# Mixture-of-experts layer: expert result rows through a DRAM scratch and an indirect gather in place of a permutation per job

## The chip, the cores and the metric

The kernel runs on one core of one Trainium2 chip. The metric is the device time of one execution in microseconds (us). TensorE is called PE in the rows, VectorE DVE, ScalarE ACT, GpSimd POOL and SyncE SP; SP issues the transfers of the weights.

## What is computed

Two layers over 256 context tokens and 256 latent tokens of width 1024, all float32. Layer 0 is attention and a dense SwiGLU, layer 1 a Mamba-2 scan and a mixture of experts; a final RMSNorm follows. The change lies in the mixture of experts, which runs on the 256 latent tokens alone:

```python
def _moe(x, router, w_gate, w_up, w_down):
    logits = (x @ router).astype(jnp.float32)
    top_v, top_i = lax.top_k(logits, TOP_K)              # TOP_K = 2
    top_w = jax.nn.softmax(top_v, axis=-1)
    gates = jnp.sum(jax.nn.one_hot(top_i, N_EXPERTS, dtype=jnp.float32) * top_w[..., None], axis=-2)
    gates = gates.astype(x.dtype)
    out = jnp.zeros_like(x)
    for e in range(N_EXPERTS):                           # N_EXPERTS = 8
        out = out + gates[..., e:e + 1] * _swiglu(x, w_gate[e], w_up[e], w_down[e])
    return out
```

`_swiglu` is `(silu(x @ w_gate) * (x @ w_up)) @ w_down` with a hidden width of 3584. Every token has exactly two experts.

## The kernel before

**Jobs.** The experts run as jobs of up to 128 tokens each. There are eight jobs, one for each expert, and up to three more (`EXTRA`) where an expert has over 128 tokens; the number of the last job is read from a table at run time. All jobs but the last run in a hardware loop (`Fori`, the call `job(j, True)`), the last one is written out behind it (`job(last_job, False)`). In the execution shown 336 halves of weights are loaded, 42 to a job, so eight jobs ran and seven of them in the loop.

**Weights.** Each matrix comes as halves of 1 MB (128 partitions x 2048 float32). A float32 product is made of three passes over rounded numbers: ACT rounds a half to `m_hi` (L1038), DVE takes the rest `m_lo` (L1696, in place of the raw half `m_raw`), and PE multiplies hi x hi, hi x lo and lo x hi (L2349, L2352, L2353). A half is so 12 products of 128x512. `m_raw`/`m_lo` is a ring of seven halves, `m_hi` a ring of six. SP loads a half (L587) once PE has released the one seven before it (`moe_free`). ACT and DVE work three halves ahead of PE (`LEAD = 3`) in program order. I number a job's halves v0 to v41.

**Order of a job.** The list `MSEQ` sets the order on PE, ACT and DVE alike. For each of seven hidden chunks cc there are G (gate, 2 halves), U (up, 2 halves), T (four transposes of the hidden chunk cc - 1) and D (down product of chunk cc - 2, 2 halves, into PSUM banks 6 and 7). Behind the first G and U stand four items C, and behind T of cc = 3 stands one item P. Near the end come X0 and X1, which fetch the tokens of the next job by a permutation product (L1871), then the last T, D5 and D6.

**Return of the rows.** At a job's end ACT copies the result of the down products to `ye_hi` (L1101) and DVE takes the rest `ye_lo` (L1799). P transposes the job's 0/1 placement matrix `permg` (L1808) on PE (L2403), and ACT copies it to `permT` (L1093). In the C items of the next job (`give_back`) PE multiplies `permT` with `ye_hi` and `ye_lo` (L2343, L2344), so that each result row stands at its token, and DVE multiplies it by the gate and adds it to `macc` (L1792). The first job's C items work on zeroes. The last job's rows are returned by four more `give_back` calls behind it: nine times four in all.

**PSUM.** The items U, T and C share a ring of three banks (`mv_bank`), G, X and P a ring of two (`ma_bank`). The third C item has the bank that U0 had two items before and so waits for DVE's product `hm` of chunk 0 (L1823).

```python
elif kind in "UT":
    pe.wait_ge(mv_free, m_v[it] - 2 + 3 + NMV * j)
...
if MSEQ[n_ + 1][0] == "C":
    pe.wait_ge(*((ma_full, m_a[it] + 3 + NMA * j) if kind == "G" else (mv_full, m_v[it] + 1 + NMV * j)))
    pe.sem_inc(moe_free, 1)
```

## Time and profile before

| what | value |
|---|---|
| time, median of 3 runs (lowest, highest) | 2177.17 us (2175.35, 2177.74) |
| the profiled execution: own time / span | 2177.15 us / 2175.3 us |
| PE / DVE / ACT / POOL busy, share of the span | 94% / 73% / 51% / 4% |
| mean granted TensorE clock, share of full | 0.975 |
| loads of `m_raw`: issues, size, median time to landing | 3 x 112, 1024 KB, 5.1 to 5.3 us |

"Busy" is the share of the whole span in which an engine ran something. PE's products overlap: each is shown with 0.39 us, though at the full clock the next begins 0.227 us after it, so durations of products must not be added and starts are read. A row of a timeline is: start, duration, engine, line, operation, output<-inputs, and in brackets the idle time ahead of it with what ended it.

### The profile page before, as it was taken

The page shows a single profiled execution, that of the slowest core. Times are in us where ns is not written, and L with a number is a line of the kernel's source. Part 1 is how long each engine was busy: PE and PEld are TensorE (multiplying, and loading weights), DVE is VectorE, ACT ScalarE, POOL GpSimd, SP SyncE. Part 2 cuts the span into 40 slices and gives each one's busy share as a digit, 9 for nine tenths or more (in the row PEclk, how much of TensorE's full clock was granted, in tenths as well). Part 3 has the DMA queues.
Part 4 walks back from the last instruction along what each step waited for, and adds up shares of the span by engine and source line. Part 5 has one row for each costly group of instructions (what it writes and reads, how often), then busy time and mean ns, then how long its engine had stood idle before and what let it go on. Part 6 is the DMA issues. An engine that isn't in the chain of part 4 may idle for free.

```text
span 2175.3 us, 27785 instructions
## 1 busy us (share of the span) xinstructions
PE 2053.6 (94%) x10176; PEld 1653.4 (76%) x10176; DVE 1591.7 (73%) x1551; ACT 1102.7 (51%) x1137; POOL 81.5 (4%) x55
## 2 busy tenths in 40 slices
PE   5999899999999799989979999999999999999996
PEld 4766678888888688839557878788787878878785
DVE  3674577666663676589258888888888888888886
ACT  4463422222222433413136777767777776777774
POOL 0001000000000100035000000000000000000000
PEclk8999999999999999998979999999999999999998
DMA  9363355444431133411239989899998999999893
GB/s 345 105 233 109 105 174 174 147 143 141 168 135 59 59 97 95 138 56 61 74 110 326 373 313 374 313 358 348 338 374 298 374 340 343 347 338 375 316 369 150
DMA packets 236154, 494.61 MB, mean 227 GB/s; under 512 B 10344, under 2 KB 51736, under 8 KB 236088
## 3 DMA queue, kind: packets, MB, share of 16 engines
q1 hardware_dynamic: 231960, 490.46, 63.2%
q0 software_dynamic: 896, 2.22, 0.3%
q10 hardware_dynamic: 3232, 1.03, 0.2%
q8 instruction: 44, 0.72, 0.1%
q14 instruction: 22, 0.18, 0.0%
HBM read 492.61 MB, written 1.06 MB: 227 GB/s over the span
## 4 chain that ended last, share of the span: by engine, by line
PE 63%; issue 24%; DVE 8%; ACT 3%; DMA 1%; POOL 1%; SPq 0%; DVEq 0%; ACTq 0%; PEldq 0%; POOLq 0%
PE PS L2349 13%; PE PS L2353 13%; PE PS L2352 13%; PE PS L1931 4%; PE PS L1933 4%; PE PS L1932 4%; PE PS L1871 3%; PE PS L2297 3%; ACT m_hi L1038 2%; PE PS L2396 1%; PE PS L2025 1%; DMA w_raw<-in_attn_w_qkv 1%; PE PS L2234 1%; PE PS L1884 1%; PE PS L2275 1%
## 5 line engine op out<-in xcount | busy, mean ns | idle before, releaser
L1696 DVE TENSOR_TENSOR m_lo<-m_raw,m_hi 128x2048 fp32r<-128x2048 f32 x336 | 751.7, 2287 | 155.3 <-ACT m_hi L1038 154.3
L1038 ACT ACTIVATE m_hi<-m_raw 128x2048 fp32r<-128x2048 f32 x336 | 619.9, 1907 | 52.9 <-DMA m_raw<-in_moe_w_gate 37.6
L2349 PE MATMUL PS<-m_hi,xe_hi 128*128 128x512 f32 x896 | 352.5, 393 | 9.9 <-DVE m_lo L1696 5.9
L2353 PE MATMUL PS<-m_hi,xe_lo 128*128 128x512 f32 x896 | 350.9, 392 | 0.0
L2352 PE MATMUL PS<-m_lo,xe_hi 128*128 128x512 f32 x896 | 350.8, 392 | 0.0
L2349 PEld LDWEIGHTS PS<-m_hi,xe_hi 128*128 128x128 f32 x896 | 169.6, 189 | 47.9 <-DVE m_lo L1696 8.8
L2353 PEld LDWEIGHTS PS<-m_hi,xe_lo 128*128 128x128 f32 x896 | 169.5, 189 | 35.7
L2352 PEld LDWEIGHTS PS<-m_lo,xe_hi 128*128 128x128 f32 x896 | 169.5, 189 | 35.0
L2349 PE MATMUL PS<-m_hi,hT_hi 128*128 128x512 f32 x448 | 179.2, 400 | 0.0
L1931 PE MATMUL PS<-a_hi,f_hi 128*128 128x512 f32 x448 | 175.3, 391 | 1.8 <-DVE a_lo L1380 1.8
L2353 PE MATMUL PS<-m_hi,hT_lo 128*128 128x512 f32 x448 | 174.9, 390 | 0.0
L2352 PE MATMUL PS<-m_lo,hT_hi 128*128 128x512 f32 x448 | 174.5, 389 | 0.0
L1933 PE MATMUL PS<-a_hi,f_lo 128*128 128x512 f32 x448 | 174.4, 389 | 0.0
L1932 PE MATMUL PS<-a_lo,f_hi 128*128 128x512 f32 x448 | 174.3, 389 | 0.0
L1375 DVE TENSOR_TENSOR f_lo<-f_raw,f_hi 128x2048 fp32r<-128x2048 f32 x42 | 96.0, 2289 | 75.1 <-ACT f_hi L870 75.1
L870 ACT ACTIVATE f_hi<-f_raw 128x2048 fp32r<-128x2048 f32 x42 | 80.0, 1910 | 109.5 <-DMA f_raw<-in_ffn_w_gate 69.2
L1091 ACT ACTIVATE modb<-PS 128x512 f32<-128x512 f32 x56 | 33.5, 599 | 163.6 <-PE PS L2353 163.5
L879 ACT ACTIVATE h_hi<-slab 128x512 fp32r<-128x512 f32 x28 | 17.7, 632 | 171.2 <-DVE slab L1395 171.2
L1408 DVE TENSOR_TENSOR slab<-slab,PS 128x512 f32<-128x512 f32 x112 | 74.0, 683 | 39.6 <-PE PS L1933 39.0
L1931 PEld LDWEIGHTS PS<-a_hi,f_hi 128*128 128x128 f32 x448 | 84.1, 188 | 21.2 <-issue 2.5
L2353 PEld LDWEIGHTS PS<-m_hi,hT_lo 128*128 128x128 f32 x448 | 84.1, 188 | 18.4
L1933 PEld LDWEIGHTS PS<-a_hi,f_lo 128*128 128x128 f32 x448 | 84.1, 188 | 17.6
(324 smaller groups left out, 3272.4 us busy)
## 6 DMA issues: line engine op xcount, KB each, us to landing
m_raw<-in_moe_w_gate SPq DMA_DIRECT2D x112, 1024.0 KB, 5.2
m_raw<-in_moe_w_up SPq DMA_DIRECT2D x112, 1024.0 KB, 5.3
m_raw<-in_moe_w_down SPq DMA_DIRECT2D x112, 1024.0 KB, 5.1
slab<-in_w_mod SPq DMA_DIRECT2D x19, 2048.0 KB, 9.8
s_raw<-in_ssd_w_in SPq DMA_DIRECT2D x20, 1024.0 KB, 5.3
f_raw<-in_ffn_w_gate SPq DMA_DIRECT2D x14, 1024.0 KB, 5.0
f_raw<-in_ffn_w_up SPq DMA_DIRECT2D x14, 1024.0 KB, 5.0
f_raw<-in_ffn_w_down SPq DMA_DIRECT2D x14, 1024.0 KB, 4.8
```

Of the source, the lines that this page charges most:

```text
L870: nc.scalar.activation(f_hi[:, slot, :], f_raw[:, slot, :], ACT.Copy).then_inc(fhi_ready, 1)
L1038: nc.scalar.activation(m_hi[:, v % HS_, :], m_raw[:, v % RS, :], ACT.Copy).then_inc(moe_hi, 1)
L1375: nc.vector.tensor_tensor(f_lo[:, slot, :], f_raw[:, slot, :], f_hi[:, slot, :].bitcast(F32), ALU.subtract)\
L1408: nc.vector.tensor_tensor(f, f, v_bank(g), ALU.add).then_inc(v_free, 1)
L1696: nc.vector.tensor_tensor(m_lo[:, v % RS, :], m_raw[:, v % RS, :], m_hi[:, v % HS_, :].bitcast(F32), ALU.subtract)\
L1871: last = nc.tensor.matmul(bank, a, b, start=(i == 0), stop=(i == len(pairs) - 1))
L1931: nc.tensor.matmul(bank, ah, bh, start=(start and i_ == 0), stop=False)
L1932: nc.tensor.matmul(bank, ah, bl, start=False, stop=False)
L1933: last = nc.tensor.matmul(bank, al, bh, start=False, stop=(stop and i_ == len(pairs) - 1))
L2349: ins = nc.tensor.matmul(bank, hi, w_hi, start=start, stop=False)
L2352: nc.tensor.matmul(bank, hi, w_lo, start=False, stop=False)
L2353: return nc.tensor.matmul(bank, lo, w_hi, start=False, stop=stop)
```

## The change

In every job but the last, ACT copies the result from PSUM to `y_out` (the place of `ye_hi`) and stores it, 128 rows of 4 KB, to the DRAM scratch `y_rows` at row 128j, by a transfer that ACT issues itself. Items C and P are gone, and the making of `permg` and `ye_lo` in all jobs but the last. In the last job DVE first works out, for each token, at which one or two rows of the scratch its results lie and with what gates (`find_rows`); POOL then gathers them by four indirect transfers into `macc` and `y_back` (that take up the first and the second row of each token), and DVE combines them behind the item D3 (`gather_gated`). The last job's own rows still go by the permutation; its placement matrix is transposed in X0. The scratch rows of the unused extra jobs are filled with numbers once, by POOL, ahead of the jobs. The ring of U and T has two banks now, that of G and X three.

```diff
@@ -415,26 +424,22 @@
         for cc in range(FC):
             MSEQ += [("G", cc), ("U", cc)]
-            if cc == 0:
-                MSEQ += [("C", i) for i in range(2 * LT)]
             if cc >= 1:
                 MSEQ.append(("T", cc - 1))
-            if cc == 3:
-                MSEQ.append(("P", 0))
             if cc >= 2:
                 MSEQ.append(("D", cc - 2))
...
-            return PS[:, m_v[it] % 3, :]
+            return PS[:, m_v[it] % 2, :]
...
-            return PS[:, 3 + m_a[it] % 2, :]
+            return PS[:, 2 + m_a[it] % 3, :]
@@ -668,13 +673,22 @@
-            pool.memset(macc, 0.0).then_inc(moe_zeroed, 1)
...
+            for j in range(NJ):
+                pool.memset(jobno[:, j:j + 1], float(j)).then_inc(jobno_ready, 1)
+            pool.sem_inc(yehi_ready, 2)
+            for m in range(EXTRA):
+                pool.dma_start(y_rows[(NE - 1 + m) * P:(NE + m) * P, :], const[:, 0:D]).then_inc(y_filled, 16)
...
+            pool.wait_ge(rowi_ready, 1)
+            pool.wait_ge(y_stored, 16 + 16 * last_job)
...
+            for tt in range(LT):
+                for c, dst in ((0, macc), (1, y_back)):
+                    pool.indirect_dma_start(dst[:, tt, :], None, y_rows[:, :],
+                                            bass.IndirectOffsetOnAxis(ap=rowi[:, c, tt:tt + 1], axis=0)).then_inc(y_fetched, 16)
@@ -1097,8 +1113,13 @@
                 act.wait_ge(down_full, 1 + j)
+                act.wait_ge(y_stored, 16 + 16 * j)
                 for hf in range(2):
-                    nc.scalar.activation(ye_hi[:, hf * N:hf * N + N], PS[:, 6 + hf, :], ACT.Copy).then_inc(yehi_ready, 1)
+                    nc.scalar.activation((y_out if more else ye_hi)[:, hf * N:hf * N + N], PS[:, 6 + hf, :], ACT.Copy)\
+                        .then_inc(yehi_ready, 1)
+                if more:
+                    act.wait_ge(yehi_ready, 4 + 2 * j)
+                    act.dma_start(y_rows[bass.ds(j * P, P), :], y_out).then_inc(y_stored, 16)
@@ -1803,12 +1823,47 @@
+            def find_rows():
...
+                step(nc.vector.tensor_scalar(here, rankj[:, :, :], 0.5, None, ALU.is_ge))
...
+                step(nc.vector.tensor_copy(rowi[:, :, :], rowf[:, 0, :, :]))
+                dve.sem_inc(rowi_ready, 1)
+
+            def gather_gated():
+
+                dve.wait_ge(y_fetched, 64)
+                for tt in range(LT):
+                    nc.vector.tensor_scalar(macc[:, tt, :], macc[:, tt, :], rowg[:, 0, tt:tt + 1], None, ALU.mult).then_inc(macc_ready, 1)
+                    dve.wait_ge(macc_ready, 2 * tt + 1)
+                    nc.vector.scalar_tensor_tensor(out=macc[:, tt, :], in0=y_back[:, tt, :], scalar=rowg[:, 1, tt:tt + 1],
+                                                   in1=macc[:, tt, :], op0=ALU.mult, op1=ALU.add).then_inc(macc_ready, 1)
+
             def job(j, more):
-                for tt in range(LT):
-                    nc.vector.tensor_scalar(permg[:, tt, :], iota1, rankj[:, tt, bass.ds(j, 1)], None, ALU.is_equal)\
-                        .then_inc(permg_ready, 1)
                 if more:
                     find_tokens(j + 1)
+                else:
+                    find_rows()
...
-                    elif kind == "C":
-                        give_back(cc, mv_bank(it), m_v[it] + 1 + NMV * j, j)
+                    elif it == ("D", 3) and not more:
+                        gather_gated()
...
-                rest_outputs(2 * j)
+                if not more:
+                    rest_outputs(2 * j)
@@ -2361,14 +2418,14 @@
                     elif kind in "UT":
-                        pe.wait_ge(mv_free, m_v[it] - 2 + 3 + NMV * j)
+                        pe.wait_ge(mv_free, m_v[it] - 1 + 3 + NMV * j)
...
-                        if MSEQ[n_ + 1][0] == "C":
-                            pe.wait_ge(*((ma_full, m_a[it] + 3 + NMA * j) if kind == "G" else (mv_full, m_v[it] + 1 + NMV * j)))
-                            pe.sem_inc(moe_free, 1)
...
                     elif kind == "D":
+                        if cc == 0:
+                            pe.wait_ge(yehi_ready, 2 + 2 * j)
...
-                    elif kind == "C":
-                        give_back(cc, mv_bank(it), m_v[it] - 2 + 3 + NMV * j, 2 + 2 * j)
```

On PE, in the loop of the jobs, this stands before between the last product of U0 and the first of G1; `xe` are the job's tokens, `PS` is PSUM:

```order
2396 L2353 MATMUL PS<-m_hi,xe_lo 128x512
2397 L2339 REGISTER_ALU
2398 L2340 ISA
2399 L2343 MATMUL PS<-ye_hi,permT 128x512
2400 L2344 MATMUL PS<-ye_lo,permT 128x512
...
2408 L2343 MATMUL PS<-ye_hi,permT 128x512
2409 L2344 MATMUL PS<-ye_lo,permT 128x512
2410 L2367 REGISTER_ALU
2411 L2379 REGISTER_ALU
2412 L2349 MATMUL PS<-m_hi,xe_hi 128x512
```

And this stands there now; the eight products of the C items and their waits are gone:

```order
2396 L2410 MATMUL PS<-m_hi,xe_lo 128x512
2397 L2424 REGISTER_ALU
2398 L2436 REGISTER_ALU
2399 L2406 MATMUL PS<-m_hi,xe_hi 128x512
2400 L2409 MATMUL PS<-m_lo,xe_hi 128x512
```

On ACT, the end of a job in the loop before, with the last rounding of a half ahead of it:

```order
475 L1038 ACTIVATE m_hi<-m_raw 128x2048
476 L1101 ACTIVATE ye_hi<-PS 128x512 x2
477 L1103 REGISTER_ALU
478 L1103 COMPARE_AND_BRANCH
```

And now (`H` at that place is `y_out`); the store stands ahead of the branch, so ahead of the next job's roundings v3 and v4:

```order
473 L1052 ACTIVATE m_hi<-m_raw 128x2048
474 L1116 ISA
475 L1118 ACTIVATE H<-PS 128x512 x2
476 L1121 ISA
477 L1122 ISA
478 L1122 DMA y_rows<-H 128x1024
479 L1124 REGISTER_ALU
480 L1124 COMPARE_AND_BRANCH
```

## Rows read from the trace of the kernel before

**Rows 1.** The page's slices: busy tenths of PE and of the DMA engines.
```profile
PE   5999899999999799989979999999999999999996
...
DMA  9363355444431133411239989899998999999893
```

**Rows 2.** Timeline of PE around the C items of the third job.
```profile
1404.91 0.39 PE L2353 MATMUL PS<-m_hi,xe_lo 128*128 128x512 f32 x1
1405.69 0.49 PE L2343 MATMUL PS<-ye_hi,permT 128*128 128x512 f32 x1 [0.38 <-PE PS L2353]
...
1408.44 0.50 PE L2343 MATMUL PS<-ye_hi,permT 128*128 128x512 f32 x1 [1.56 <-DVE modb L1823]
...
1409.66 0.46 PE L2349 MATMUL PS<-m_hi,xe_hi 128*128 128x512 f32 x1
...
1413.31 0.40 PE L2349 MATMUL PS<-m_hi,xe_hi 128*128 128x512 f32 x1
```

**Rows 3.** The same of the first and the last job, around their C items.
```profile
1151.81 0.39 PE L2353 MATMUL PS<-m_hi,xe_lo 128*128 128x512 f32 x1
...
1155.61 0.39 PE L2349 MATMUL PS<-m_hi,xe_hi 128*128 128x512 f32 x1
...
2043.28 0.39 PE L2353 MATMUL PS<-m_hi,xe_lo 128*128 128x512 f32 x1
...
2047.07 0.40 PE L2349 MATMUL PS<-m_hi,xe_hi 128*128 128x512 f32 x1
```

**Rows 4.** The chain that ended last, at item P of the second job: start, length.
```profile
1322.27 0.22 PE PS L2403 x2
```

**Rows 5.** Timeline of DVE at the start of the third job.
```profile
1395.69 1.28 DVE L1799 TENSOR_TENSOR ye_lo<-PS,ye_hi 128x512 fp32r<-128x512 f32 x2
1396.89 0.47 DVE L1808 TENSOR_SCALAR mod_all<-const,rankj 128x128 f32<-128x128 f32 x2
...
1397.77 4.49 DVE L1696 TENSOR_TENSOR m_lo<-m_raw,m_hi 128x2048 fp32r<-128x2048 f32 x2
1403.29 4.49 DVE L1696 TENSOR_TENSOR m_lo<-m_raw,m_hi 128x2048 fp32r<-128x2048 f32 x2 [1.03 <-ACT m_hi L1038]
```

**Rows 6.** Timeline of PE: the first product of the third and the last job.
```profile
1394.14 0.49 PE L2349 MATMUL PS<-m_hi,xe_hi 128*128 128x512 f32 x1 [0.85 <-DVE m_lo L1696]
...
2032.50 0.49 PE L2349 MATMUL PS<-m_hi,xe_hi 128*128 128x512 f32 x1 [0.70 <-DVE m_lo L1696]
```

**Rows 7.** Windows: stretch, its length, busy of PE, PEld, DVE, ACT, POOL, PEclk, DMA share, GB/s.
```profile
1310.00:1377.00 67.00, 67.00 (x306) 55.52 (x305) 57.95 (x33) 47.93 (x33) 0.00 (x0) 1.00 1.01 374
1384.00:1388.00 4.00, 4.00 (x19) 3.29 (x19) 2.95 (x3) 4.00 (x4) 0.00 (x0) 1.00 0.42 109
1409.00:1417.00 8.00, 8.00 (x29) 6.33 (x29) 6.42 (x6) 0.04 (x1) 0.00 (x0) 0.79 0.34 100
10.00:20.00 10.00, 6.94 (x77) 6.74 (x81) 6.17 (x16) 6.39 (x16) 0.00 (x0) 1.00 1.05 395
```

**Rows 8.** Transfers of 512 KB: ACT's issue; POOL's issues with their landing.
```profile
1125.14 0.34 ACTq L1046 DMA_DIRECT2D AT<-in_final_g  x1
...
L624 POOL DMA_DIRECT2D modb<-gate_rows x4: 535/550/588, 175.1 to 176.7; - x4
...
DMA to landing us min/median/max: 4.3/5.7/8.7
```

**Rows 9.** Timeline of DVE: small steps ahead of the jobs; the last job; the end.
```profile
1130.36 1.32 DVE L1769 TENSOR_TENSOR rt<-rt 128x1 f32<-128x1 f32 x7
...
2123.01 6.70 DVE L1696 TENSOR_TENSOR m_lo<-m_raw,m_hi 128x2048 fp32r<-128x2048 f32 x3 [0.19 <-ACT m_hi L1038]
2130.03 2.29 DVE L1696 TENSOR_TENSOR m_lo<-m_raw,m_hi 128x2048 fp32r<-128x2048 f32 x1 [0.33 <-ACT m_hi L1038]
...
2157.14 2.82 DVE L1792 SCALAR_TENSOR_TENSOR mod_all<-PS,gatej,mod_all 128x512 f32<-128x512 f32 x4 [0.94 <-PE PS L2344]
...
2166.90 0.75 DVE L1848 TENSOR_SCALAR H<-H,stat 128x1024 f32<-128x1024 f32 x1
```

More of the change, by code:

```diff
@@ L235, in backbone @@
         rankj = sb("rankj", [P, LT, NJ])
-        gatej = sb("gatej", [P, LT, NJ + 1])
+        gatej = sb("gatej", [P, LT, NJ])
+        jobno = sb("jobno", [P, NJ])
+        jt = sb("jt", [P, 4, LT, NJ])
+        rowf = sb("rowf", [P, 2, 2, LT])
+        rowi = sb("rowi", [P, 2, LT], mybir.dt.uint32)
+        rowg = rowf[:, 1, :, :]
+        y_back = AT_[:, 2048:4096].rearrange("p (t d) -> p t d", t=LT)
         tabf = sb("tabf", [P, 8])
         tabi = sb("tabi", [P, 8], I32)
+        y_rows = nc.dram_tensor("y_rows", [(NJ - 1) * P, D], F32, kind="Internal").ap()
         gate_rows = nc.dram_tensor("gate_rows", [2, 2, D], F32, kind="Internal").ap()
@@ L1063, in _ @@
             act.sem_inc(ma_free, 2)
+            act.wait_ge(y_filled, 16 * EXTRA)
+            act.sem_inc(y_stored, 16)
             for i in range(2):
@@ L1077, in job @@
                                 round_half(v, j)
-                    if kind in "GP":
+                    if kind == "G" or it == ("X", 0) and not more:
                         act.wait_ge(ma_full, m_a[it] + 3 + NMA * j)
@@ L1804, in _ @@
             rest_tokens(0)
+            def find_rows():
+                here, row, gate_, pick_ = (jt[:, i, :, :] for i in range(4))
+                tmp, total = rowf[:, 0, 0, :], rowf[:, 0, 1, :]
+                jobs_ = jobno[:, :].unsqueeze(1).to_broadcast([P, LT, NJ])
+                dve.wait_ge(jobno_ready, NJ)
+                step(nc.vector.tensor_scalar(here, rankj[:, :, :], 0.5, None, ALU.is_ge))
+                step(nc.vector.scalar_tensor_tensor(out=here, in0=rankj[:, :, :], scalar=P + 0.5, in1=here, op0=ALU.is_le, op1=ALU.mult))
+                step(nc.vector.scalar_tensor_tensor(out=here, in0=jobs_, scalar=tabf[:, EXTRA + 1:EXTRA + 2], in1=here,
+                                                    op0=ALU.is_lt, op1=ALU.mult))
+                step(nc.vector.scalar_tensor_tensor(out=row, in0=jobs_, scalar=float(P), in1=rankj[:, :, :], op0=ALU.mult, op1=ALU.add))
+                step(nc.vector.tensor_tensor(row, row, here, ALU.mult))
+                step(nc.vector.tensor_tensor(gate_, gatej[:, :, :], here, ALU.mult))
+                step(nc.vector.tensor_reduce(tmp, row, AX.X, ALU.max))
+                step(nc.vector.tensor_reduce(total, row, AX.X, ALU.add))
+                step(nc.vector.tensor_tensor(total, total, tmp, ALU.subtract))
+                for c, r_ in enumerate((tmp, total)):
+                    step(nc.vector.tensor_tensor(pick_, row, r_.unsqueeze(2).to_broadcast([P, LT, NJ]), ALU.is_equal))
+                    step(nc.vector.tensor_tensor(pick_, pick_, gate_, ALU.mult))
+                    step(nc.vector.tensor_reduce(rowg[:, c, :], pick_, AX.X, ALU.add))
+                step(nc.vector.tensor_scalar(rowf[:, 0, :, :], rowf[:, 0, :, :], -1.0, 0.0, ALU.add, ALU.max))
+                step(nc.vector.tensor_copy(rowi[:, :, :], rowf[:, 0, :, :]))
+                dve.sem_inc(rowi_ready, 1)
@@ L1806, in job @@
             def job(j, more):
-                for tt in range(LT):
-                    nc.vector.tensor_scalar(permg[:, tt, :], iota1, rankj[:, tt, bass.ds(j, 1)], None, ALU.is_equal)\
-                        .then_inc(permg_ready, 1)
                 if more:
                     find_tokens(j + 1)
+                else:
+                    find_rows()
+                    for tt in range(LT):
+                        nc.vector.tensor_scalar(permg[:, tt, :], iota1, rankj[:, tt, bass.ds(j, 1)], None, ALU.is_equal)\
+                            .then_inc(permg_ready, 1)
@@ L2362, in job @@
                     kind, cc = it
-                    frees = n_ > 0 and MSEQ[n_ - 1][0] in "GU" and kind in "UT"
-                    if kind in "GP":
-                        pe.wait_ge(ma_free, m_a[it] - 1 + 4 + NMA * j)
+                    frees = n_ > 0 and MSEQ[n_ - 1][0] in "GU"
+                    if kind == "G" or it == ("X", 0) and not more:
+                        pe.wait_ge(ma_free, m_a[it] - 2 + 4 + NMA * j)
                         bank = ma_bank(it)
                     elif kind in "UT":
-                        pe.wait_ge(mv_free, m_v[it] - 2 + 3 + NMV * j)
+                        pe.wait_ge(mv_free, m_v[it] - 1 + 3 + NMV * j)
                         bank = mv_bank(it)
@@ L2399, in job @@
                         last.then_inc(mv_full, 1)
-                    elif kind == "P":
-                        pe.wait_ge(permg_ready, LT + LT * j)
+                    elif it == ("X", 0) and not more:
+                        pe.wait_ge(permg_ready, LT)
                         for tt in range(LT):
```

40 lines of the change are left out of this document (20 added, 20 removed).

## The prediction, made before the changed kernel ran

> **What bounds the kernel now.** I read the page's slices first [rows 1]. The jobs fill the last 19 of 40 slices of 54 us. PE is at 9 tenths there in all but the last, and the DMA engines are at 8 or 9; the first question is which of them sets the pace of the jobs. The windows answer it. In a stretch of 67 us inside a job PE is never idle and the weights come at 374 GB/s [rows 7]. PE's own pace asks for the same: a chunk is 72 products 0.227 us apart and a T of 0.44 us, so 16.8 us for six halves, 6.29 MB, which is 375 GB/s. So that stretch cannot tell which is the limit. Two others can. At the end of a job, where the loads have run ahead of PE, the DMA engines fall to 0.42 with 109 GB/s: the ring is full and they wait for PE. And in the first 20 us of the kernel they move 395 GB/s for 10 us [rows 7]. PE is the bound, with some 5% of room above it in the transfers.
>
> Then the timeline of PE, looking for what it does beside weight products. It shows the C items at once. In the third job the last product of U0 starts at 1404.91, so the next weight product could start at 1405.14; it starts at 1409.66 [rows 2]. Those 4.52 us are eight products and two waits, 0.38 us for U0 to end and 1.56 us for DVE's L1823, which frees the bank. DVE has L1823 queued behind two halves of `m_lo` that end at 1407.8 [rows 5]. Behind the gap the clock is at half speed for a while: the window of 8 us shows 0.79 [rows 7], and the first nine products take 3.65 us, from 1409.66 to 1413.31 [rows 2], where 9 x 0.227 = 2.04 us are usual.
>
> **What the change removes.** (1) *The C items.* Each of eight jobs has them. First and last job: 1152.04 to 1155.61 and 2043.51 to 2047.07, 3.57 and 3.56 us [rows 3]; the six between read like rows 1, with 4.45 to 4.53 us (together 27.02). Sum 34.15 us, all on PE and so on the path, provided that PE finds G1's weights ready; that is checked below. (2) *The slow clock behind them.* PE is granted half its speed, 1.2 GHz, behind two of the eight C blocks; the others show 1.00 in the same window. The two cost 1.6 us each [rows 2], 3.2 us. The gap at the turn of the loop (0.85 us of waiting, [rows 6]) stays, but the clock is at full speed behind it in every job. (3) *Item P*, 0.22 us on PE's chain [rows 4]: it goes from seven jobs, and the last keeps it inside X0: 1.5 us. DVE's `ye_lo` (1.28 us) and `permg` (0.47 us) leave seven jobs too [rows 5]; they are worth nothing by themselves, since DVE waits for ACT just behind them, but they are room. Sum removed: 38.9 us.
>
> **Is G1 ready 4.5 us earlier?** The third job starts at 1394.14 [rows 6]. With 12 x 0.227 = 2.72 us a half, PE wants v3 at 1402.3, v4 at 1405.1, v5 at 1407.9 and v6 at 1410.6. DVE ends v3 and v4 at 1400.0 and 1402.3, v5 and v6 at 1405.5 and 1407.8 [rows 5]: 2.3 to 2.9 us early each. The order of ACT now has the store ahead of v3. ACT issues 512 KB in 0.34 us [rows 8]; with the wait for its own two copies (0.1 us, a guess from ACT's gaps) v3 to v6 shift by 0.45 us, and 1.9 us of cover are left. What is queued behind ACT's store is just these roundings; DVE waits for them, then PE. The store's other wait (the previous store) is 120 us old, and PE's new wait in D0 is for a copy made ten halves earlier. Both cost nothing. The rings of banks: with two banks T waits for the T or U two items before it. DVE frees U0's bank behind v6, near 1408.5, and T0 wants it near 1416.0 (six halves behind 1399.6). Nothing. If all this cover were gone each job would lose at most ACT's 0.45 us plus what the store takes from the loads, next.
>
> **What it adds to the transfers.** A job loads 42 x 1.049 = 44.04 MB and now stores 0.52 MB. Its period is on average (2043.28 - 1151.81) / 7 = 127.35 us [rows 3] and should become about 122.2 us: 365 GB/s. That is under the 374 that PE's stretch has shown and the 395 of the kernel's start, so it is a matter of delay, not of rate. At 374 GB/s a store holds the loads back by 1.4 us. In a chunk the tightest rounding on ACT has about 1 us from landing to its turn, but ACT then waits for PE for 3 us, and a half that comes 4 us late still reaches PE in time. X0 and X1 (3.6 us without weights) and the turn of the loop give the ring time to fill. I take 0 for seven stores; the bounds are -0 (nothing in them can speed PE up) and 7 x 1.4 = 9.8 us.
>
> The Trainium skill, DMA: Bandwidth & Descriptors, section Bandwidth, says that HBM gives a core about 358 GB/s and that this side limits loads. By it a job of 44.56 MB could not take less than 124.5 us, 2.3 us more than I count, and the forecast would be some 17 us higher. The 67 us at 374 GB/s disagree; 0.01 of rival A's chance is left to it.
>
> **The last job.** *find_rows*: 17 dependent steps of DVE of 0.2 us each (seven such steps take 1.32 us, [rows 9]), 3.4 us, and `permg` 0.47 us, ahead of v3. DVE is free 1.6 us into the job (1395.69 against 1394.14), so v3 is done at 1.6 + 3.4 + 0.5 + 2.25 = 7.7 us, and PE wants it at 8.2. It fits by half a us; I take 0.2, bounds 0 and 3.4. *The gather*: 4 x 512 KB = 2.1 MB beside the loads, 5.6 us at 374 GB/s. A direct transfer of that size takes POOL 0.55 us and lands after 4.3 to 8.7 us [rows 8]; an indirect one is not in this trace, so its bounds are that and several times that. It starts some 8 us into the job, when the row numbers and the last store are there, and it delays loads by up to 5.6 us where about 4 to 5 are free: I take 0.7 us, bounds 0 and 5.6. *gather_gated* stands in DVE's queue behind v34. Where that is: from G1's first product, 2047.07 [rows 3], PE has 26 halves, five T and P until D3, 70.8 + 2.4 us, so D3 begins at 2120.3 and the three `m_lo` from 2123.01 on are v33 to v35, the next is v36 [rows 9]. Price: two multiplications of 0.75 and two of the kind of L1792 on 1024 columns, 2 x 2 x 0.70 [rows 9], 4.3 us with its waits. v35 ends at 2129.7 today, pushed by 4.3 us at 2134.0; PE wants it five halves into D3, at 2133.9. v36 would end at 2136.3 and is wanted at 2137.1, and behind it DVE has waits of its own that take up the rest. So 0.2 us, bounds 0 and 4.3. Sum for the last job: 1.1 us.
>
> **The end.** The four `give_back` calls have two banks in turn. The third product waits for DVE's first accumulation (2157.14 + 0.7) where it had a bank of its own: 0.4 us. The memsets of POOL that go, and its three fills and eleven memsets that come, lie near 1045 us, where POOL has 60 us until anyone needs them: 0.
>
> **Sum.** 38.9 - 1.1 - 0.4 = 37.4 us. The profiled execution has a span of 2175.3 and 2177.15 us in all (1.85 around it); that is the median to 0.02 us. 2177.15 - 37.4 = 2139.7, so 2140 us.
>
> **The rivals.** *A, the loads become the bound.* Stores and gather cost their full transfer time: 9.8 + 5.6 - 0.7 = 14.7 us more, 2154 us. For it: DMA share of 1.01 inside the job. Against it: 395 GB/s at the start, idle DMA at the end of each job. Chance 0.07. *B, a new wait in place of the old.* PE comes to G1 4.5 us earlier and finds ACT and DVE late, for the store, a late landing of v7 or v8 or a slower turn of the loop: 1 us a job, 8 us in all, 2148. The rows give 1.9 us of cover. Chance 0.12. *C, slower than before.* DVE waits in `gather_gated` for the gather with all later `m_lo` of the last job behind it. It comes there 2127.5 - 2032.5 = 95 us into the job [rows 6, 9], 91.5 without the C items, so 83 us behind the gather's start. Every us that the gather takes beyond that is lost in full. It eats up the gain at about 83 + 37 = 120 us, or 30 us for each transfer, over three times the slowest 8.7 us [rows 8]; 127 us would give 2184. Chance 0.02.
>
> The Trainium skill, SBUF — State Buffer, section Who interferes with whom, says that a DVE instruction with two inputs in SBUF contends with GpSimd's reads; `m_lo` is one. That is a reason why the gather could be several times slower here than [rows 8]; no row shows an indirect transfer beside `m_lo`.
>
> *D, the change does less than it says*: the eight jobs and 36 calls of L2343 are counted in the trace, and the order of PE shows them gone. Only the clock is a matter of chance: half speed behind other gaps, at 1.6 us each; two such stay inside the range.
>
> **How the numbers follow.** The forecast with its small errors (2135 to 2145) 0.77, B 0.12, A 0.07, C 0.02, something else 0.02. The range must reach over B: 2134 to 2150, a little below the sum, in case last job and end cost nothing and the spread of 2 us between runs helps. A measurement of this kernel can tell about 0.2% (4 us) from no change. Faster 0.97, same 0.01, slower 0.02.
>
> **What would show it.** Starts of the jobs' first products about 122.2 us apart; G1's first product 0.23 us behind U0's last; the granted clock at 1.00 there. ACT's store of 0.34 us ahead of v3, with v3 to v6 still early. DVE not idle in front of `gather_gated`. A wait of PE on `m_lo` in the first chunk, in every job, would mean B; a wait of ACT on `m_raw` all through the chunks, A; a long idle of DVE ahead of the combination in the last job, C. The forecast is wrong if the ring of loads has less delay to give than I read from single rows.

## The result, and the profile after

| what | value |
|---|---|
| before on the same chip, median (lowest, highest) | 2177.45 us (2175.35, 2177.8) |
| the changed kernel, median of 4 runs (lowest, highest) | 2142.97 us (2140.61, 2145.15) |
| ratio, with its 95% interval | 0.9843 [0.9826, 0.986] |
| the profiled execution: own time / span / mean granted clock | 2141.27 us / 2139.4 us / 0.975 |

The changed kernel is 34.5 us faster. The forecast was 2140 us, with 2134 to 2150 as the range: the median lies 3 us above the one and inside the other.

The page after the change: slices of PE and of the DMA engines, and three DMA issues (number of issues, size, median us to landing).

```profile
PE   5999899999999899989888999999999999999996
...
DMA  9362355344542122422055999999999999999993
...
m_raw<-in_moe_w_up SPq DMA_DIRECT2D x112, 1024.0 KB, 6.9
...
y_rows<-H ACTq DMA_DIRECT2D x7, 512.0 KB, 5.5
...
mod_all<-y_rows,rowi POOLq DMA_INDIRECT x2, 7.9
```

The digits of the slices change little against [rows 1]: DMA is at 9 in all of the last 18 slices but the very last, where it was at 8 in four of them before. A load lands after 6.4 to 6.9 us (5.1 to 5.3 before). The transfers are closer to their limit than they were, and PE still sets the pace, which the windows and the timeline show.

Timeline of PE after the change, in the third job, around the place where the C items stood (start, duration; compare [rows 2]).

```profile
1398.63 0.39 PE L2410 MATMUL PS<-m_hi,xe_lo 128*128 128x512 f32 x1
1398.86 0.39 PE L2406 MATMUL PS<-m_hi,xe_hi 128*128 128x512 f32 x1
```

G1's first product begins 0.23 us behind U0's last, in every one of the eight jobs. Nothing is left of the 4.52 us there.

Timeline of PE after: the first product of the first, third and last job, then the first product of the first and of the third of the final `give_back` calls.

```profile
1140.90 0.79 PE L2406 MATMUL PS<-m_hi,xe_hi 128*128 128x512 f32 x1 [4.02 <-DVE xe_lo L1807]
...
1387.85 0.49 PE L2406 MATMUL PS<-m_hi,xe_hi 128*128 128x512 f32 x1 [0.85 <-DVE m_lo L1717]
...
1999.17 0.49 PE L2406 MATMUL PS<-m_hi,xe_hi 128*128 128x512 f32 x1 [0.70 <-DVE m_lo L1717]
...
2119.77 0.47 PE L2400 MATMUL PS<-ye_hi,permT 128*128 128x512 f32 x1 [2.27 <-DVE ye_lo L1819]
...
2121.42 0.50 PE L2400 MATMUL PS<-ye_hi,permT 128*128 128x512 f32 x1 [0.48 <-DVE mod_all L1812]
```

The same two outer rows of the kernel before, which are needed beside [rows 6].

```profile
1138.78 0.79 PE L2349 MATMUL PS<-m_hi,xe_hi 128*128 128x512 f32 x1 [4.02 <-DVE xe_lo L1787]
...
2156.25 0.50 PE L2343 MATMUL PS<-ye_hi,permT 128*128 128x512 f32 x1 [2.10 <-DVE ye_lo L1799]
```

These starts cut the span into four pieces, and the difference of the two profiled executions can be placed:

| piece | before | after | difference | the prediction's terms |
|---|---|---|---|---|
| up to the first product of the jobs | 1138.78 | 1140.90 | +2.1 | 0 |
| seven periods of the loop | 893.72 | 858.27 | -35.5 | -35.3 |
| last job, to the first `give_back` | 123.75 | 120.60 | -3.2 | -3.6 + 1.1 |
| the end | 19.05 | 19.63 | +0.6 | +0.4 |
| span | 2175.3 | 2139.4 | -35.9 | -37.4 |

The periods from the second to the sixth are 122.29 or 122.30 us long, the first 124.66 and the seventh 122.14. Windows of the changed kernel: the long stretch of [rows 7], and the first 54 us of the kernel (columns as in [rows 7]).

```profile
1310.00:1377.00 67.00, 67.00 (x323) 56.13 (x322) 54.71 (x31) 48.12 (x38) 0.00 (x0) 1.00 1.02 377
0.00:54.00 54.00, 30.57 (x348) 25.38 (x349) 18.88 (x37) 20.62 (x33) 3.66 (x12) 0.84 0.95 328
```

The first 54 us of the kernel before:

```profile
0.00:54.00 54.00, 31.66 (x357) 26.45 (x358) 20.73 (x38) 22.37 (x37) 3.54 (x12) 0.87 0.98 345
```

PE is never idle over 67 us, and the transfers come at 377 GB/s with stores among them. The granted clock is 1.00 inside all the jobs; only the ten products at the start of the first job run at half speed, as they did before.

What the new work looks like. ACT behind its copies at the turn into the third job, before the change: the load of a function table that stands ahead of the roundings in the jobs of the loop.

```profile
1394.52 1.28 ACT L1038 ACT_TABLE_LOAD   x1
```

ACT after the change: the store and the same table load at the same turn, then the rounding of v3 at the turn into the last job.

```profile
1388.47 0.35 ACTq L1122 DMA_DIRECT2D y_rows<-H  x1
1389.35 1.28 ACT L1052 ACT_TABLE_LOAD   x1 [1.04 <-issue]
...
2000.60 1.92 ACT L1052 ACTIVATE m_hi<-m_raw 128x2048 fp32r<-128x2048 f32 x1 [0.83 <-ACT H L1118]
```

DVE in the last job: first and last step of `find_rows`, and v3; much later the first step of the combination.

```profile
2000.88 0.17 DVE L1832 TENSOR_SCALAR jt<-rankj 128x22 f32<-128x22 f32 x1
...
2004.34 0.17 DVE L1847 CAST rowi<-rowf 128x4 uint32<-128x4 f32 x1
2005.15 2.28 DVE L1717 TENSOR_TENSOR m_lo<-m_raw,m_hi 128x2048 fp32r<-128x2048 f32 x1
...
2090.62 0.74 DVE L1854 TENSOR_SCALAR mod_all<-mod_all,rowf 128x1024 f32<-128x1024 f32 x1
```

PE in the last job: the first product that reads v3's `m_lo`.

```profile
2007.83 0.39 PE L2409 MATMUL PS<-m_lo,xe_hi 128*128 128x512 f32 x1
```

POOL: the first of the four indirect transfers; the other three follow 0.30 us after one another.

```profile
2006.31 2.01 POOL L690 DMA_INDIRECT mod_all<-y_rows,rowi  x1 [957.63 <-POOLq L686]
```

`find_rows` takes 3.6 us (3.4 were counted). The store delays the rounding of v3 by 1.1 us in the loop (it starts 2.75 us into a job, 1.68 before) and by 1.0 us at the turn into the last job (1.43 us into it, 0.39 before), where 0.45 was counted. In the loop PE does not wait for it: `m_lo` of v3 is ready 1.5 us before the product that reads it (2.6 before the change), and the least distance in these traces, where PE does wait, is 0.39. In the last job the distance is 0.4 us, and the product stands 8.66 us into the job where it stands at 8.51 in the others: PE waits 0.15 us there. DVE comes to the combination at 2090.62 without any idle time in front, nearly 70 us after the gather has landed.

### The profile page after: what moved, and what is told of

It is laid out like the page before. It is cut to its first block, busy times and chain, and to the rows that moved or that the text cites. A ratio compares the mean times of both kernels' runs of the same rounds, so it can differ in the third digit from the quotient of the medians.

```text
span 2139.4 us, 27489 instructions
## 1 busy us (share of the span) xinstructions
PE 2029.2 (95%) x10098; PEld 1639.3 (77%) x10098; DVE 1565.4 (73%) x1511; ACT 1106.5 (52%) x1130; POOL 87.6 (4%) x69
## 4 chain that ended last, share of the span: by engine, by line
PE 63%; issue 24%; DVE 8%; ACT 2%; DMA 1%; POOL 1%; SPq 0%; ACTq 0%; DVEq 0%; PEldq 0%; POOLq 0%
PE PS L2406 13%; PE PS L2410 13%; PE PS L2409 13%; PE PS L1988 4%; PE PS L1990 4%; PE PS L1989 4%; PE PS L1928 3%; PE PS L2354 3%; DVE m_lo L1717 1%; PE PS L2449 1%; PE PS L2082 1%; PE PS L1941 1%; DMA slab<-in_w_mod 1%; PE PS L2291 1%; PE PS L2332 1%
## 5 line engine op out<-in xcount | busy, mean ns | idle before, releaser
L1989 PEld LDWEIGHTS PS<-a_lo,f_hi 128*128 128x128 f32 x448 | 84.1, 188 | 17.2
```

Of the source, the lines that this page charges most:

```text
L1989: nc.tensor.matmul(bank, ah, bl, start=False, stop=False)
```

## The experiments

The theory that the experiments test: PE is the bound; the time that went was PE's own products, its waits and its half clock at the C items; store and gather hide in the slack of the transfers, up to some 395 GB/s. The rivals: the additions cost several us that the sum has at 0 or 1; the gain came from the wait alone and the products cost nothing; the transfers would be the bound with a little more. All but e11 are edits of the changed kernel. "PE waits" are idle times in the timeline of PE. The runs stand on several chips; the kernel before had medians of 2177.4 to 2177.8 us beside them.

**e1: the changed kernel again**, no edit.

> The changed kernel once more, for its spread and for a second profile. Its four times so far are 2140.6, 2141.3, 2144.7 and 2145.2 us. The trace puts the gain of the jobs at 36 us and a loss of 2 us ahead of them, in the first 54 us, whose code is unchanged. Theory T (the part ahead of the jobs varies by itself, since the loads of the start land sooner or later): times between 2139 and 2146 again, in a second profile the jobs are again 122.3 us long, and the first product of the first job begins anywhere from 1138 to 1145. Rival R (the scratch or its fill costs time ahead of the jobs): it begins at 1140.9 or later in every profile of kernels with the scratch and at 1138.8 in those of the kernel before.

2141.34 us (2138.93 to 2143.98), ratio 0.983 [0.9811, 0.9849]. Its profile was taken of its longest run, 2143.98 us, and shows a wait of PE that the first profile doesn't, in the last job. ACT waits for two loads, DVE behind it, and PE for DVE.

ACT, DVE and PE in this order (e1).

```profile
2018.46 1.92 ACT L1052 ACTIVATE m_hi<-m_raw 128x2048 fp32r<-128x2048 f32 x1 [3.18 <-DMA m_raw<-in_moe_w_gate]
2023.09 1.92 ACT L1052 ACTIVATE m_hi<-m_raw 128x2048 fp32r<-128x2048 f32 x1 [2.71 <-DMA m_raw<-in_moe_w_up]
...
2025.04 2.29 DVE L1717 TENSOR_TENSOR m_lo<-m_raw,m_hi 128x2048 fp32r<-128x2048 f32 x1 [2.33 <-ACT m_hi L1052]
2027.24 0.68 DVE L1878 TENSOR_TENSOR modb<-modb,PS 128x512 f32<-128x512 f32 x1
...
2028.06 0.49 PE L2406 MATMUL PS<-m_hi,xe_hi 128*128 128x512 f32 x1 [2.07 <-DVE modb L1878]
...
2028.70 0.63 PE L2410 MATMUL PS<-m_hi,xe_lo 128*128 128x512 f32 x1
```

A window beside it (e1, columns as in [rows 7]):

```profile
2014.00:2022.00 8.00, 8.00 (x39) 6.61 (x38) 5.34 (x3) 2.51 (x2) 0.00 (x0) 1.00 1.04 396
```

The first profile has such a wait of ACT too, with none of PE behind it:

```profile
2022.05 1.92 ACT L1052 ACTIVATE m_hi<-m_raw 128x2048 fp32r<-128x2048 f32 x1 [3.02 <-DMA m_raw<-in_moe_w_up]
```

PE stands before U2, whose bank U1 had (two banks in turn now), and DVE frees it behind the late `m_lo`. PE waits 2.07 us and then gets half the clock for seven products, 1.8 us. The last job takes 124.45 us here, 3.9 more than in the first profile. The gather has just been issued (2005 to 2014 us). From there on the transfers run at 392 to 400 GB/s for 24 us in both profiles, the rate at which e7 finds their ceiling, and the late loads fit that; whether they reach PE differs from run to run. It is not the only cause of the spread: e2 has no gather, and one of its runs took 2143.44 us.

The start of the jobs differs by itself too: the first job's first product stands at 1139.68 here, at 1140.90 in the first profile and at 1138.78 in the kernel before. The ten kernels below have it between 1137.70 and 1143.39; the latest belongs to a kernel with the code of before, so the scratch and its fill are not what moves it.

**e2: without the additions.** This kernel leaves out the seven stores, `find_rows`, the four indirect transfers and the combination: the rows of all jobs but the last are missing from its output.

```diff
-                    act.dma_start(y_rows[bass.ds(j * P, P), :], y_out).then_inc(y_stored, 16)
...
-                    find_rows()
...
-                    pool.indirect_dma_start(dst[:, tt, :], None, y_rows[:, :], ...)
...
-                        gather_gated()
```

> Leaves out the seven stores, find_rows, the gather and gather_gated, so the rows of the first seven jobs are not added to the result; the fill of the scratch stays. It prices all that the change adds. Theory: the additions are hidden, jobs stay at 122.3 us and the last job shortens by 0 to 1 us; time within 1.5 us of the changed kernel. Rival A (transfers on the path): the jobs get up to 1.4 us shorter each and the last by up to 5, so 10 to 15 us less.

2139.52 us (2138.92 to 2143.44), ratio 0.9832 [0.9812, 0.9851], against 2141.34 with the additions: 1.8 us, less than either range is wide. By the profiles the last job takes 120.25 us without them and 120.60 (first profile) or 124.45 (e1) with them. The seven periods together are 858.23 us without the stores and 858.27 with them. The additions cost between 0.4 and 4.2 us, all of it in the last job, and the rival by which they cost ten and more falls.

**e3: without the wait ahead of the loop's turn.** In both kernels PE waits at the end of a job until its own down products have been written, and raises a semaphore then. Here ACT waits for the count of the products itself.

```diff
-                        if cc == FC - 1:
-                            pe.wait_ge(moe_free, RS + NHU + NHU * j)
-                            pe.sem_inc(down_full, 1)
...
-                act.wait_ge(down_full, 1 + j)
+                act.wait_ge(moe_free, RS + NHU + NHU * j)
```

> PE no longer waits for its own last product to end before it tells ACT that the down products are done; ACT waits for the counter moe_free instead, which that product raises. Theory: the gap of 0.85 us at the turn of each job is partly this wait (a product takes 0.39 us from its start, 0.16 us beyond the next start) and partly the branch; expected 0.2 to 0.6 us a job less, 2 to 4 us in all, 2138 to 2140. Rival: the gap is the loop's branch and register arithmetic alone, no change.

2133.74 us (2130.77 to 2138.38), ratio 0.9801 [0.978, 0.9823]: 7.6 us below e1, nearly twice the most that was expected (2 to 4 us). Timeline of PE at the turn (e3).

```profile
1384.56 0.39 PE L2410 MATMUL PS<-m_hi,hT_lo 128*128 128x512 f32 x1
1384.79 0.39 PE L2406 MATMUL PS<-m_hi,xe_hi 128*128 128x512 f32 x1
```

The last product of one job and the first of the next are 0.23 us apart where the gap was 1.24 from start to start. So the whole gap was that wait, the loop's branch costs PE nothing, and the "[0.85 <-DVE m_lo]" of the profile ([rows 6] and its like) named another releaser than the one that counted. The periods are 121.2 us, 1.07 shorter; the seven of them together are 7.4 us shorter than in the first profile, nearly the whole gain. It also uses up what the store had left: `m_lo` of v3 is now ready 0.41 to 0.48 us before its product in the loop, so less than 0.1 us remains, and in the last job PE waits 0.86 us for v3, behind `find_rows`.

**e4: eight products in the place of the C items**, without their waits. Their result goes to a bank that nobody reads.

```diff
+                    if it == ("G", 1):
+                        for i in range(8):
+                            nc.tensor.matmul(PS[:, 5, :], xe_hi[:, 0, :], xe_hi[:, 0:4, :]..., start=..., stop=...)
```

> The changed kernel with eight products of 128x512 in front of G1 in every job, as the C items had them, into a free bank that nobody reads, with no waits. It divides the 34 us of the C items into products and waits. Theory: the products alone cost 8 x 0.227 = 1.8 us a job, 14.5 us in all, and jobs of 124.1 us at full clock; the other 20 us of the C items were waits. Rival: the products were the whole price since the waits would hide behind them (4.5 us a job, 34 us).

2154.14 us (2152.97 to 2155.17), ratio 0.9895 [0.9873, 0.9917]: 12.8 us above e1. The periods are 124.13 us, so 1.84 longer, and 8 x 0.23 = 1.84. Eight jobs make 14.7; the medians give 1.9 less, which is inside the spread of the start. The products were paid in full, which refutes that they were free.

**e5: the wait alone.** PE waits before G1 until U0's bank is free, as the third C item did, without products.

```diff
+                    if it == ("G", 1):
+                        pe.wait_ge(mv_free, m_v["U", 0] + 1 + 3 + NMV * j)
```

> The changed kernel with one wait put back: PE waits in front of G1 for DVE's product hm of chunk 0, as the third C item did, but with no products. DVE has two halves of m_lo ahead of it and ends it near 14.2 us into a job, where PE could begin G1 at 11.0 us. Theory: 3.2 us in each job of the loop, 1.5 to 3 in the first and the last, 20 to 26 us in all, and in some jobs a stretch at half clock behind it. Rival: the products made DVE late, so without them the wait is short, under 1 us a job.

2192.51 us (2191.76 to 2194.55), ratio 1.0064 [1.0045, 1.0082]: slower than before the change, and 51.2 us above e1. Timeline of PE (e5).

```profile
1412.90 0.79 PE L2406 MATMUL PS<-m_hi,xe_hi 128*128 128x512 f32 x1 [4.30 <-DVE modb L1878]
```

The window there, with the columns of [rows 7]:

```profile
1412.00:1420.00 8.00, 7.10 (x19) 5.63 (x20) 5.17 (x4) 1.03 (x1) 0.00 (x0) 0.58 0.50 143
```

The wait is 4.24 to 4.30 us in seven jobs and 2.25 in the first. That is 32 us. Behind it the clock falls to half in each of those seven, for 11 to 13 products each, 87 in all, and not in the first; each costs 0.2 us more, 17.5 us. The sum, 49.6 us, is the 51.2 but for 1.6. Both parts were larger than expected: DVE frees the bank later than was counted, and the half clock came behind every one of the long waits.

**e10: the products and then the wait**, both edits above at once. Ten runs.

> e5 with the eight dead products of e4 ahead of its wait, so that PE does in each job what the C items made it do, products and a wait for L1878. If the two prices simply add: 2192.5 + 12.8 = 2205 us. If the products only fill the wait: 2192.5. Theory: the 51 us of e5 are 8 x 4.2 us of waiting and some 17 us of half clock behind it; with the products the idle time shrinks from 4.3 to about 2.5 us and the clock stays up in most jobs, so faster than e5 though it does more: 2175 to 2183 us.

2176.13 us (2174.07 to 2177.96), ratio 0.9992 [0.9983, 1.0001]. This kernel does more than e5 and is 16 us faster. Timeline of PE (e10).

```profile
1406.85 0.49 PE L2406 MATMUL PS<-m_hi,xe_hi 128*128 128x512 f32 x1 [2.48 <-DVE modb L1878]
```

The window there, with the columns of [rows 7]:

```profile
1406.00:1414.00 8.00, 7.15 (x31) 5.93 (x32) 5.13 (x4) 2.63 (x3) 0.00 (x0) 1.00 0.70 245
```

Waits 0.44 + 7 x 2.48 = 17.8 us, products 64 x 0.227 = 14.5, half clock in two jobs (17 products) 3.4: 35.7 us, and 34.8 were measured over e1. So products and wait together, with the clock that goes with them, give back all that the change had gained. The time of the kernel before is explained by PE at this one place, without any part for store, gather or ring of loads.

**e11: the kernel before, without the wait ahead of the turn** (the edit of e3).

> The kernel before with e3's edit alone. Theory: the turn of the loop is the same in both kernels (0.85 us of idle), so it is worth the same 7 to 8 us here: 2169 to 2171. Rival: PE comes to the C items 1 us earlier and waits 1 us longer for DVE, nothing is gained.

2185.11 us (2184.01 to 2190.34), ratio 1.0035 [1.0022, 1.0049]. The edit that gave 7.6 us after the change costs 7.4 us before it. Timeline of PE at the third C item (e11).

```profile
1415.32 0.79 PE L2343 MATMUL PS<-ye_hi,permT 128*128 128x512 f32 x1 [2.60 <-DVE modb L1823]
```

The window there, with the columns of [rows 7]:

```profile
1416.00:1424.00 8.00, 8.00 (x26) 6.38 (x25) 6.49 (x5) 0.00 (x0) 0.00 (x0) 0.67 0.09 12
```

The gap at the turn is gone, and the wait in the C items has grown from 1.56 to 2.60 us: the wait for DVE has taken the gain over, as the rival for this run had it. Behind it the clock is at half speed in six jobs (62 products) where it was in two (16), which makes 46 x 0.2 = 9 us. With 6 x 1.04 us more of waiting in the six middle jobs, 0.5 more in the last and 7.5 less at the turns that is 8 us; 7.4 were measured. The profile is of the longest run, 2190.34 us, and in it the jobs also start 4.6 us later than in the kernel before, in code ahead of them that the edit does not touch; both together are its 13 us over the kernel before.

**e6: the store four times**, three more of 512 KB to a place of their own.

```diff
+                    for i in range(3):
+                        act.dma_start(y_more[i], y_out).then_inc(y_stored, 16)
```

> Four stores of 512 KB at the end of each job in place of one (the other three to a second scratch that nobody reads). A job then moves 44.0 + 2.1 = 46.1 MB in 122.3 us, 377 GB/s. Theory (a ring with 4 to 5 us of delay to give, and rates up to 395 GB/s): 3 x 1.4 = 4.2 us more delay at each job's start, ACT's issue 3 x 0.34 us later; up to 2 us a job, 0 to 14 us in all. Rival A (no room in the transfers): 4.2 us a job, 29 us in all.

2158.17 us (2151.91 to 2160.16), ratio 0.9901 [0.9875, 0.9926]: 16.8 us over e1, more than the 14 that the theory allowed. Timelines of ACT and PE at the start of the third job (e6).

```profile
1387.69 0.35 ACTq L1123 DMA_DIRECT2D y_rows<-H  x1
1388.07 2.83 ACTq L1125 DMA_DIRECT2D y_more<-H  x3
1391.42 1.28 ACT L1053 ACT_TABLE_LOAD   x1 [3.90 <-issue]
...
1397.01 0.50 PE L2409 MATMUL PS<-m_hi,xe_hi 128*128 128x512 f32 x1 [1.48 <-DVE m_lo L1720]
```

The window there, with the columns of [rows 7]:

```profile
1395.00:1455.00 60.00, 58.52 (x264) 48.03 (x263) 54.76 (x30) 47.29 (x32) 0.00 (x0) 1.00 1.04 391
```

Two things are in this figure. Three more issues hold ACT for 2.83 us, its roundings come late, and PE waits 1.3 to 1.9 us for v3 in each of the six jobs in the middle. And the transfers run at 391 GB/s for 60 us while PE is idle for 1.5 us in all. The first is a price of ACT's queue and not of bandwidth, and it is nearly all: in these six jobs v3's first product on `m_lo` stands 1.6 to 2.2 us later than in the changed kernel, 11.5 us together, and the clock is at half speed behind two of the waits, 3.2 us, where the seven periods have grown by 15.0 us. In the last job PE waits 2.69 us for a half whose load came late, as in e1. For the bytes of three more stores that leaves well under 1 us in the seven periods, and of the one store that the kernel has, e2 shows 0.04 us in all seven periods.

**e7: the gather four times**, the last four transfers being the ones that count; 6.3 MB more in the last job.

```diff
+            for rep in range(4):
+              if rep:
+                pool.wait_ge(y_fetched, 64 * rep)
...
-                dve.wait_ge(y_fetched, 64)
+                dve.wait_ge(y_fetched, 256)
```

> The gather is done four times over in the last job, each time after the one before has landed, so DVE's combination comes behind 16 indirect transfers (8.4 MB). One gather lands 17 us after its first issue in the trace of the changed kernel. Theory: four take 65 to 70 us, still ahead of the combination, which DVE reaches 83 us behind the gather's start; the extra 6.3 MB cost at most a few us of delay of the loads: 0 to 8 us. Rival C (the combination waits for the gather): DVE idle in front of it and 10 us or more.

2156.32 us (2154.04 to 2157.31), ratio 0.99 [0.9882, 0.9918]: 15.0 us over e1, about twice the most that was expected (8). Windows of the last job (e7).

```profile
2006.00:2036.00 30.00, 28.37 (x129) 22.89 (x128) 22.52 (x13) 16.03 (x12) 12.30 (x9) 1.00 1.04 399
2036.00:2076.00 40.00, 32.36 (x131) 24.52 (x130) 27.56 (x15) 23.64 (x16) 12.69 (x7) 0.96 1.04 398
2076.00:2106.00 30.00, 30.00 (x138) 24.85 (x137) 27.75 (x18) 22.94 (x16) 0.00 (x0) 1.00 1.04 396
```

The first step of the combination on DVE:

```profile
2103.05 0.75 DVE L1857 TENSOR_SCALAR mod_all<-mod_all,rowf 128x1024 f32<-128x1024 f32 x1
```

Over 100 us the transfers move 396 to 399 GB/s, and PE, which never waited in such a stretch before, is idle for 7.6 us of one window of 40. The last job takes 136.05 us, 15.4 over the first profile's and 11.6 over e1's, and 6.3 MB at 0.395 MB/us are 15.9 us. So here rival A holds: behind one gather the room is used up, and further bytes cost most or all of their time. Rival C does not: even with four rounds DVE has no idle time ahead of the combination.

**e8: e3 with the four indirect transfers spread over the job**, each released when DVE has made so many `m_lo` of the last job: 5, 11, 17 and 23.

```diff
+                    pool.wait_ge(moe_lo, (5, 11, 17, 23)[2 * tt + c] + NHU * last_job)
```

> e3 with the four indirect transfers apart: POOL starts one when DVE has made v4, v10, v16 and v22 of the last job, so about 17 us apart, in place of four within 8 us. The last job took 120.6 us in one profile of the changed kernel and 124.5 in another, where a load landed late (ACT idle 3.2 us for m_raw) and PE waited 2.1 us, with a stretch at half clock behind it. Theory: a transfer of 512 KB each 17 us fits into the room between 375 and about 396 GB/s, so the last job has no wait but the 0.9 us at v3: 121 us in every run, 0 to 4 us less than e3 and a smaller spread, 2129 to 2133. Rival: the spread comes from the start of the kernel alone, and nothing changes.

2132.74 us (2131.59 to 2138.39), ratio 0.9803 [0.9788, 0.9818]. One us below e3, inside the spread. The runs lie in two groups, at 2131.6 to 2132.7 and at 2137.4 to 2138.4, the longer ones with a lower mean clock (0.973 and 0.974 against 0.976 to 0.978), so the spread stays though the transfers of the gather are apart. Like e2's, that speaks against the gather as its only cause; what makes it was not found. The profiled run shows waits of PE of 0.86 us and 0.20 us in the last job and nothing else.

**e9: all of it together.** e3; `find_rows` and `permg` of the last job moved from its start to behind D0; the indirect transfers released at DVE's 16th, 22nd, 28th and 34th `m_lo`; the combination at D6, where DVE has idle time; the four last `give_back` calls with a bank each.

```diff
+                    elif it == ("D", 0) and not more:
+                        find_rows()
...
+                    elif it == ("D", FC - 1) and not more:
+                        gather_gated()
...
-                give_back(i, PS[:, i % 2, :], i - 1 + 3 + NMV + NMV * last_job, 2)
+                give_back(i, PS[:, i, :], 3 + NMV + NMV * last_job, 2)
```

> e8 with three more edits in the last job: find_rows and permg behind D0 in place of the job's start (e3 waited 0.9 us on v3 there), the four transfers at v16, v22, v28 and v34, gather_gated behind the last product, where DVE is idle for 7 us, and a bank of its own for each of the four give_back calls. Theory: 0.9 + 0.4 us less than e8, 2128 to 2131. Rival: the combination at the end delays ye_lo and costs up to 4 us.

2130.37 us (2128.88 to 2133.11), ratio 0.9783 [0.977, 0.9796]: the fastest of all, 47 us below the kernel before and 11 below e1, with a narrower range than e3 and e8. Timeline of DVE (e9).

```profile
2103.18 1.28 DVE L1859 SCALAR_TENSOR_TENSOR mod_all<-AT,rowf,mod_all 128x1024 f32<-128x1024 f32 x1
2107.36 1.29 DVE L1822 TENSOR_TENSOR ye_lo<-PS,ye_hi 128x512 fp32r<-128x512 f32 x2 [2.90 <-ACT ye_hi L1121]
```

The combination stands in time that DVE spends waiting for the last down products, with 2.90 us to spare, and PE has no wait inside any job.

## Why the prediction came out

**What bounds the kernel: right.** PE is never idle in the long window after, at 377 GB/s, and e7 found the ceiling of the transfers at 396 to 399 GB/s, where the prediction put it at 395 by the kernel's first 20 us.

**What goes: right in size.** The gaps of the six middle jobs read like rows 2 (the prediction says rows 1, a slip without consequence). C items, half clock and P were 35.3 us in the seven periods, and the periods are 35.5 us shorter; they were to be 122.2 us and are 122.3. e4, e5 and e10 split the block: the products cost their full time, the wait and the clock the rest, and put back together they give the time of the kernel before within 2 us.

**That G1 is ready: right, with a term mis-sized.** The store delays ACT's roundings by 1.1 us in the loop and by 1.0 at the turn into the last job, not by 0.45. The issue is 0.35 us, near the 0.34 of [rows 8]; the 0.1 us guessed for what stands around it is 0.7 in the loop, 0.5 of it behind the issue, for which the profile names no releaser. The cover held it: of 2.2 us at v3 1.1 are left, where 1.9 were to be. Rival B did not come in the loop. It did in e1, once, in the last job.

**The stores at 0: right.** e2 has the seven periods at 858.23 us without and 858.27 us with them.

**The last job: right as a sum in one profile, not in the other.** 1.1 us were counted. The first profile shows the job 3.15 us shorter where the C items alone were 3.56, so 0.4 us, 0.15 of it the wait at v3 for which 0.2 was taken; the second shows 4.2. The term that was mis-sized is the gather's 0.7 us: it has two values in these runs, about 0 and about 4, the latter inside its bounds of 0 and 5.6; that the sum of 1.1 lies between the two is luck. In the slow case it works as the bounds said, by delayed loads, and then through a bank, U2's, for which no row of before could show a wait. An indirect transfer lands after 7.9 us, near the direct ones' 4.3 to 8.7.

**The end: mis-sized by little.** The `give_back` wait is 0.48 us as worked out (0.4), and `ye_lo` comes 0.17 later than before.

**What the sum did not have.** The jobs begin 2.1 us later in the profile. The delay arises in the first 54 us, with code there that the change doesn't touch: the transfers came at 328 GB/s there and the clock was 0.84, where the kernel before had 345 and 0.87. Over the thirteen profiles that start varies by 5.7 us without relation to the edits, so the median's 3 us over the forecast are of the size of this spread and of e1's wait; which of them it is, can't be told.

**The rate of the transfers, and rival C.** By the Trainium skill, DMA: Bandwidth & Descriptors, section Bandwidth, a period of 44.56 MB would take 124.5 us at 358 GB/s. The periods of 122.3 us, and 396 to 399 GB/s over 100 us in e7, disagree with that as a limit here. The Trainium skill's HBM Reference, section Specifications (TRN2), has 358 as a core's share while two cores stream and says that one core alone measures well above it; the trace of this kernel on one core agrees, with its 399. The Trainium skill's SBUF — State Buffer, section Who interferes with whom, gave part of the reason for rival C. Its direction agrees with the rows of the last section below. Its size did not matter: the combination never waited.

## What to carry to other kernels

Before a step is taken off the bounding engine, add up its products, its waits and the half clock behind them, and look at what stands ready behind it: here each of the three was paid in full. A gain that one wait gives is worth nothing while another wait for a different engine stands behind it, and less than nothing if that second wait grows and the clock falls behind it (7.4 us lost before the change, 7.6 gained after it, by the same edit). Test transfers that seem free at several times their size: the first gather cost 0.4 to 4 us, the next three 4 to 5 us each.

## What was not expected of the hardware

**The clock behind idle time.** Behind 4.3 us of idle PE, the clock fell to half in seven of seven jobs (e5), at 0.2 us for each of 11 to 13 products; behind the 2.25 us of the first job it did not. Behind 2.5 us with eight products ahead of it, it fell in two of seven (e10). But behind 2.6 us in e11, inside the C items and followed by more of them, in six of six, and behind 1.5 us at the same place in the kernel before in two of six. The length of the idle time alone doesn't order these cases; what does was not tested.

**The wait for one's own products.** A wait of PE for the count of its last product, with a semaphore raised behind it, was the whole gap of 1.0 us at the turn of the loop (e3), though the profile gave 0.85 us of it to `m_lo` of DVE.

**Issues in a row on ACT.** One issue is 0.34 us; three more directly behind it were 2.83 (e6), 0.94 each. A single store of 0.35 us between the copies and the roundings delays the roundings by 1.1 us in the loop: in e2, without it, v3's rounding starts 1.68 us into a job as in the kernel before, with it at 2.75.

**Indirect transfers beside VectorE.** The same indirect transfer holds POOL for 0.94 us or for 1.9 us and more. Timelines of POOL and DVE in e7, where the second and the third round of the gather begin.

```profile
2018.30 0.94 POOL L693 DMA_INDIRECT mod_all<-y_rows,rowi  x1 [6.51 <-DMA AT<-y_rows,rowi]
2019.54 0.94 POOL L693 DMA_INDIRECT AT<-y_rows,rowi  x1 [0.30 <-issue]
...
2022.03 2.13 POOL L693 DMA_INDIRECT AT<-y_rows,rowi  x1 [0.30 <-issue]
2033.51 1.93 POOL L693 DMA_INDIRECT mod_all<-y_rows,rowi  x1 [9.36 <-DMA AT<-y_rows,rowi]
...
2021.06 2.29 DVE L1720 TENSOR_TENSOR m_lo<-m_raw,m_hi 128x2048 fp32r<-128x2048 f32 x1 [2.81 <-ACT m_hi L1055]
...
2032.34 2.29 DVE L1720 TENSOR_TENSOR m_lo<-m_raw,m_hi 128x2048 fp32r<-128x2048 f32 x1 [2.68 <-ACT m_hi L1055]
```

The short ones begin in DVE's idle time (a third, between them, does too), the other two while `m_lo` runs. Of the sixteen in e7 the ten long ones (1.86 to 3.03 us) all begin while an `m_lo` is under way; of the six of 0.94 us five begin while none is, and one together with its start. `m_lo` keeps its 2.29 us. In the changed kernel all four begin beside `m_lo` and take 1.86 to 2.01 us. The longest, 4.37 us (e8) and 6.62 us (e9), begin inside rows of three and four `m_lo` that stand without a gap, and the one of 0.97 us in e8 begins between two of them. That is the rule of the Trainium skill's SBUF — State Buffer, section Who interferes with whom (a VectorE instruction with two SBUF inputs contends with GpSimd's reads), and these rows agree with it, at 1 us a transfer and more, on the side of GpSimd. No run changed `m_lo` to prove it.
